# Transposing every first-sweep key group on TensorE in a hybrid gated-attention and convolution encoder block

**Profiler page.** The page is one execution under the profiler, slowest core; times in us unless marked ns, Lnnn a source line. Parts: engine busy times, 40 slices in busy tenths (PEclk is TensorE's granted clock), DMA queues, the critical chain, the costliest instruction groups (busy, mean ns, idle before and its releaser), DMA issues.

```text
span 1186.5 us, 25356 instructions; the slowest of 8 cores (1168.7 to 1186.5 us)
## 1 busy us (share of the span) xinstructions
PE 1134.4 (96%) x5940; PEld 548.5 (46%) x5940; DVE 734.6 (62%) x1298; ACT 695.1 (59%) x1805; POOL 466.9 (39%) x760
## 2 busy tenths in 40 slices
PE   5899999999989999999999999999999999999997
PEld 3445444444544444454444444554444444444443
DVE  4676666666757666576776665777766444444444
ACT  5677656666556766656567765666778433333332
POOL 4555544444434444444335445434466311111111
PEclk9999999999999999999999999999999999999999
DMA  9865052116664411267524113653184857888783
GB/s 225 195 174 142 34 79 61 50 55 108 126 112 93 86 50 48 61 112 122 125 68 81 51 50 71 127 113 92 59 173 144 238 173 218 233 228 232 235 221 123
DMA packets 148478, 147.90 MB, mean 125 GB/s; under 512 B 71600, under 2 KB 120880, under 8 KB 147824
## 3 DMA queue, kind: packets, MB, share of 16 engines
q1 hardware_dynamic: 134192, 110.82, 35.3%
q0 software_dynamic: 12320, 33.63, 15.4%
q10 hardware_dynamic: 1824, 1.84, 0.5%
HBM read 101.87 MB, written 46.14 MB: 125 GB/s over the span
## 4 chain that ended last, share of the span: by engine, by line
PE 64%; DMA 12%; ACT 8%; issue 8%; DVE 6%; DVEq 1%; POOL 0%; ACTq 0%; SPq 0%; POOLq 0%
PE pb L334 29%; PE pb L528 12%; PE pb L433 9%; DMA ystg<-ytok 5%; DMA hT<-ytok 4%; PE pb L416 3%; PE pb L399 2%; PE pb L538 2%; DMA wc<-wcv 2%; DVE s L919 1%; DVE qb L881 1%; PE pb L473 1%; PE pb L448 1%; PE pb L320 1%; DMA xt<-x 1%
## 5 line engine op out<-in xcount | busy, mean ns | idle before, releaser
L334 PE MATMUL pb<-hT,wc 128*128 128x512 bf16 x2040 | 472.9, 380 | 3.5 <-DMA wc<-wcv 3.3
L334 PEld LDWEIGHTS pb<-hT,wc 128*128 128x128 bf16 x2040 | 195.4, 98 | 216.3 <-issue 10.4
L433 PE MATMUL pb<-whvz_sb,hT 128*128 128x512 bf16 x1024 | 239.5, 379 | 0.0
L528 PE MATMUL pb<-hT 128*128 128x512 bf16 x896 | 203.9, 379 | 0.1
L1187 POOL TENSOR_SCALAR s2c<-s,Dall 128x256 bf16<-128x256 f32 x124 | 64.9, 523 | 231.9 <-DVE s L919 213.3
L433 PEld LDWEIGHTS pb<-whvz_sb,hT 128*128 128x128 bf16 x1024 | 99.2, 98 | 111.7 <-issue 0.6
L919 DVE SCALAR_TENSOR_TENSOR s<-s,Dall,pb 128x256 f32<-128x256 f32 x240 | 113.7, 474 | 32.7 <-PE pb L448 18.2
L528 PEld LDWEIGHTS pb<-hT 128*128 128x128 bf16 x896 | 87.6, 98 | 99.0 <-issue 0.5
L1149 POOL TENSOR_TENSOR yc<-t,bz 128x512 bf16<-128x512 f32 (+2 forms) x64 | 81.3, 1271 | 122.5 <-DVE t L851 122.5
L1193 POOL TENSOR_TENSOR zc<-zc,sgz 128x512 f32<-128x512 f32 x64 | 96.6, 1509 | 71.2 <-ACT sgz L703 71.1
L1176 POOL TENSOR_SCALAR sst<-s,Dall 128x256 bf16<-128x256 f32 x124 | 61.7, 498 | 154.6 <-DVE s L919 126.3
(11 more groups left out here) (120 smaller groups left out, 1740.4 us busy)
## 6 DMA issues: line engine op xcount, KB each, us to landing
xt<-x SPq DMA_DIRECT2D x32, 512.0 KB, 5.3
x<-x SPq DMA_DIRECT2D x32, 512.0 KB, 6.0
out<-r POOLq DMA_DIRECT2D x31, 512.0 KB, 4.8
t_scratch<-zc SPq DMA_DIRECT2D x56, 256.0 KB, 2.1
t2i<-t_scratch SPq DMA_DIRECT2D x112, 128.0 KB, 3.1
wc<-wcv POOLq DMA_DIRECT2D x32, 256.0 KB, 9.2
hT<-yT_scratch SPq DMA_DIRECT2D x7, 1024.0 KB, 8.1
yT_scratch<-yc SPq DMA_DIRECT2D x48, 128.0 KB, 3.6
```

Of the source, the lines that this page charges most:

```text
L334: ins = e.matmul(pb[p][:, :], lhsT=wc[c % 2][p][:, k, :], rhs=h_grp(g, k), start=(k == 0), stop=(k == KC - 1))
L433: ins = e.matmul(pb[bank][:, :], lhsT=h_blk(n, k), rhs=whvz[:, k, :], start=(k == 0), stop=(k == KC - 1))
L528: ins = e.matmul(pb[bank][:, :], lhsT=yt_c(t // 4, c, c + 1)[:, 0, (t % 4) * 128:(t % 4 + 1) * 128], rhs=wo_t(c)[:, half * 512:(half + 1) ...
```

**Old kernel.**

| what | value |
|---|---|
| time, median of 3 runs | 1186.62 us (1184.65 to 1193.47) |
| profiled execution, its own time | 1188.06 us |
| its span on the slowest core | 1186.5 us |
| TensorE busy | 1134.4 us, 96% |
| VectorE busy | 734.6 us, 62% |
| ScalarE busy | 695.1 us, 59% |
| GpSimd busy | 466.9 us, 39% |
| granted TensorE clock, all cores | 0.996 to 0.997 |

**Computes.**

```python
h = rmsnorm(x, norm_g)
q, k, v, z_a, lr_f, lr_b, b_gate, c_gate, h_c, z_c = split(h @ w_in)
# attention group: 4 heads, dk 128, dv 256, log decays g_f, g_b from lr_f, lr_b
o = gla(q, k, v, g_f) + flip(gla(flip(q), flip(k), flip(v), flip(g_b), strict))
#   o_i = q_i^T S_i,  S_i = sum_{j<=i} diag(prod_{t=j+1..i} a_t) k_j v_j^T
y_a = rms_per_head(o) * gla_norm_g * silu(z_a)
# convolution group: y_c = b_gate * conv3(c_gate * h_c) * silu(z_c)
out = rmsnorm(x + concat(y_a, y_c) @ w_out, final_g)
```

**Patch.** The function that says which key groups TensorE transposes now says all of them. All that asks it follows: TensorE runs four more transposes in each of 21 groups, VectorE one more copy, the sync queue issues no transpose for ktok1, and the counts that the waits compare with change accordingly.

```diff
 def k_on_pe(h, G):
-    return G < 2 or (h == NH - 1 and (G < 4 or G == NG - 1))
+    return True
```

**Effect.** The edit cost 0.76% of the run time.

| what | before | after |
|---|---|---|
| time, median of 11 runs | 1186.22 us | 1194.07 us |
| ratio, with its 95% interval | | 1.0076 (1.0055 to 1.0098) |
| span of the slowest core, profiled execution | 1186.5 us | 1192.2 us |
| span, mean of the 8 cores | 1176.1 us | 1185.7 us |

The kernel became 0.76% slower: 0.0076 x 1186.2 = 9.0 us, between 6.5 and 11.6 us by the interval. Some executions, two of the eleven before (1250.38 and 1284.58 us), are several per cent longer than the others, and the ratios leave them out.

The account below looks back on a forecast made before the run. The prediction took TensorE to bound the four first sweeps, busy 377.30 of 384.00 us. It summed 1186.6 + 4.6 for transposes + 0.5 for new waits = 1191.7 us, between 1186.5 and 1198.5.

Parts of the forecast that it names:

- within 1%: Whole kernel's time: the outcome given 0.87, against 0.03 for faster and 0.10 for slower by over 1%.
- 21 groups at 0.22 us on TensorE, 4.6 us: First sweeps, TensorE: four overlapping transposes in each of 21 groups cost 0.22 us a group, 4.6 us.
- almost one for one: First sweeps: whatever is added to TensorE's list lengthens the kernel by nearly its own time.
- VectorE is busy 254.08 of 384.00 us, so most of the copies fits; 0.5 us for new waits: First sweeps, VectorE: most of 21 copies, 8.4 us, fits its idle time; new TensorE waits add 0.5 us in all.
- Nothing on the DMA side is on the path, so taking the transposes away gives nothing back: First sweeps, DMA queues: TensorE never waited for the 21 DMA transposes, so removing them gains nothing.
- Bank 6 and the late copy cost 0.4 us a group, 8.4 us more, about 1200 us: Strongest way to over 1% slower (chance 0.10): shared bank 6 and late copy stall TensorE in the 21 groups.

**Why the size was wrong and the direction right.**

The forecast was 1191.7 us, slower by 5.1 us and within one per cent; measured was 1.0076 times before (1.0055 to 1.0098), slower by 9.0 us. The time, 1194.07 us, lay in the stated range of 1186.5 to 1198.5 us, and "within 1%" was the outcome given 0.87. For the first sweeps the forecast was 2.1 us too low, and it was luck that it was no more: the transposes were put 1.6 us too high and VectorE's part 3.7 us too low.

**The main cause.** TensorE is busy in 377.30 of 384.00 us of the first sweeps, so work added to it, and lateness of the VectorE updates it waits for, lengthen them. The first sweeps grew by 7.2 us, from 407.8 to 415.0. With TensorE's 84 extra transposes alone they grew by 3.0 us. Of the other 4.2 us, 2.7 went when the copy was moved behind VectorE's backward scan in the changed groups, and 1.4 when it was moved behind it in one group of head 3; with both moves 410.95 us was left, the same as with the transposes alone (410.8). So the price beside the transposes is not that of 21 copies. It is that each copy, with its wait for TensorE, stands in VectorE's order ahead of a scan and a state update. TensorE shows it directly: its state matmuls waited 6.1 us in all for VectorE's updates in the changed kernel, 2.1 us with the transposes alone and 2.0 us with both moves (4.9 us before; all on core 3).

**"21 groups at 0.22 us on TensorE, 4.6 us."** Right as a term: each changed group shows +0.22 us on every core. As a contribution it was too high: with the transposes alone the sweeps grew by 3.0 us, because some of the added time fell into waits of 0.2 to 0.4 us that TensorE had for VectorE anyway. So "almost one for one" held only while VectorE was late too. Some 1.3 us of the growth is neither transposes nor these waits, with the transposes alone and in the changed kernel alike, and is not traced further. The Trainium skill, "TensorE: Matmul & The Clock Gate", Part 4: PE-mode transpose, says that the result lands in PSUM and needs a VectorE copy after it, and that a 128x128 bf16 transpose measured about 390 ns in isolation and about 275 ns in one kernel. The first is what this trace shows; on the second the trace differs: each record here is 219 ns, and four in a row hold up TensorE for 0.22 us.

**"VectorE is busy 254.08 of 384.00 us, so most of the copies fits; 0.5 us for new waits."** This is the step that failed: the term put at 0.5 us is 4.2 us. There was room in the sum, and the copies did go into it (VectorE's busy time hardly rose, 255.03 us). But the order decides: VectorE stood still 22.9 us in 13 places waiting for TensorE's transposes (1.2 us in one place before), with the backward scan and the state update behind the copy.

**What the forecast lacked: GpSimd.** The scan and GpSimd's multiply start within 0.3 us of each other and don't run together. When the scan started 0.07 us ahead it took 1.21 us and the multiply 2.19; when the multiply started 0.15 us ahead it took 1.27 and the scan 2.20. In the changed kernel one scan per core lost, and TensorE's state matmul then waited 1.08 us. GpSimd's copy of the state just before had gone ahead of the forward scan (0.48 us instead of 1.39), which put the forward scan's start back by 0.35 us, and the backward scan with it. With 21 copies added and no transposes, nine scans per core lost. The Trainium skill, "SBUF — State Buffer", Who interferes with whom, says that a VectorE instruction with two SBUF inputs contends with a GpSimd instruction that reads SBUF, that the port pair they share is an exclusive lock, and that the order of issue decides who blocks. By that rule, the trace agrees: the scan reads rm and the decays from SBUF, the multiply reads two SBUF tiles, and the loser's 2.20 us is the winner's remaining 1.12 us and its own 1.08.

**"Nothing on the DMA side is on the path, so taking the transposes away gives nothing back."** Held for the time: with the 21 DMA transposes kept beside the change the kernel took 1.0072 of before. It doesn't hold for the small shifts: keeping them let the one scan win again, and the first sweeps were 412.9 instead of 415.0 us.

**"Bank 6 and the late copy cost 0.4 us a group, 8.4 us more, about 1200 us."** The late copy was the right place to look, at a third of the price: the 21 copies ahead of the scan cost 2.7 us, 0.13 us each, and the one held scan 1.4 us. Bank 6 showed no cost: the gate projection that has to wait for it follows the state matmul at the same distance, 4.9 us in all over 24 places, before and after, and with the copies behind the scan, bank 6 shared in every group, the sweeps were as long as without copies.

**What stays open.** The last sweep, which the change doesn't touch, was 2.5 us longer in the profiled execution (225.6 against 223.1 us, mean of the cores), and the time's 9.0 us leave 1.8 us beside the first sweeps, within the interval. TensorE waits there for DMA transposes and differently on each core (219.7 to 230.5 us). The six other kernels' profiles had 223.8 to 228.1 us, and there is one profile of each. The two without the extra transposes on TensorE have the lowest, 223.1 and 223.8 us, and the six with them 225.6 to 228.1, but their cores overlap widely. Whether this is scatter or a real part of the loss isn't settled, only that missing DMA transposes don't cause it. Nor do the runs show why GpSimd's copy of the state got ahead of the forward scan in head 3: it starts at the same point, 0.33 us behind the end of the scan's input, whichever goes first. What 21 copies cost on VectorE without the transposes is open too, as the run that was to show it also made TensorE's gate projections wait for one semaphore more.

**What to carry to other kernels.**

Busy shares don't say whether an added instruction is free on an engine that works in order: look at what stands behind it in the list, what it waits for, and how soon the bottleneck needs what stands behind it. Place a copy that waits for another engine behind the work that is ready. And where two engines' instructions start within some tenths of a microsecond of each other and one of them comes out nearly twice as long, note which one pays now, because a shift of 0.1 to 0.4 us anywhere upstream can hand the bill to the other.

**What the runs showed of the hardware.**

Extra matmul work can be cheaper than its spacing on the bottleneck engine itself: 21 x 0.22 = 4.6 us of transposes lengthened the sweeps by 3.0 us. VectorE's tensor_tensor_scan of 128x512 float32 took 1.19 to 1.22 us when it started ahead of GpSimd's two-input multiply, and 2.08 to 2.21 us when it started 0.15 to 0.25 us behind, on all 8 cores the same scans. GpSimd's one-input tensor_scalar of 128x256 shows the same: 0.48 us when it went ahead of the forward scan in the changed kernel, 1.39 us when the scan went ahead before, each on all 8 cores. And the same 21 copies on VectorE cost 2.7 us ahead of a scan and nothing measurable behind it (first sweeps of 410.95 us against 410.8 without them).
